# Hybrid encoder step, end of the FFN: x1 added into y by accumulating stores and on VectorE, conv states turned earlier

### What is the reference?

```python
x = x + rms_norm(mix, norm_g[1])                 # x1
h2 = rms_norm(x, norm_g[2])
gate, val = jnp.split(h2 @ w_up, 2, axis=-1)     # d_model 1024, d_ff 3072
gate_c, ffn_conv_new = causal_dwconv(gate, ffn_conv_h, ffn_conv_w, ffn_conv_b)
f = (jax.nn.gelu(gate_c) * val) @ w_down
x = x + rms_norm(f, norm_g[3])                   # y
return x, (..., ffn_conv_new)                    # last two gate rows of each stream
```

### Which lines change?

x1 is no longer stored in a scratch tensor but straight in y. For tiles 0 to 5 GpSimd adds the normalised FFN rows to it by a DMA store that accumulates in DRAM. For tiles 6 to 8 SyncE reads x1 back from y, VectorE adds it, and SyncE stores the sum; the last tile goes in two halves of 512 columns. The transposes of the conv states move from between the down products to behind the up products of the last group, into banks 6 and 7; ScalarE copies the rows out there, and GpSimd stores them after its first accumulating store. ScalarE also takes one square root of a constant ahead of the down products.

```diff
-            sp.dma_start(x1_back[:, :, :], x1_dram.rearrange("(c p) d -> p c d", p=P)).then_inc(x1_loaded, 16)
-            for t in range(NT):
-                sp.wait_ge(y_final, t + 1)
-                sp.dma_start(rows_of(yp, ys, t), f_acc[:, t, :]).then_inc(y_stored, 16)
-            sp.wait_ge(y_stored, 16 * NT)
+            sp.dma_start(x1_back[:, 0:NPT - NACC, :], tile_rows(yp, NACC, NPT - NACC)).then_inc(x1_loaded, 16)
+            sp.dma_start(x1_back[:, NPT - NACC, :], ys).then_inc(x1_loaded, 16)
+            finals = 0
+            for t in range(NACC, NT):
+                for cols in last_columns(t):
+                    finals += 1
+                    sp.wait_ge(y_final, finals)
+                    sp.dma_start(rows_of(yp, ys, t)[:, cols], f_acc[:, t, cols]).then_inc(y_last, 16)
+            sp.wait_ge(y_last, 16 * finals)
...
-                pool.dma_start(x1_dram[t * P:(t + 1) * P, :], x1[:, :]).then_inc(x1_stored, 16)
+                pool.dma_start(rows_of(yp, ys, t), x1[:, :]).then_inc(x1_stored, 16)
...
-            pool.wait_ge(x1_loaded, 16)
-            for t in range(NT):
+            pool.wait_ge(x1_stored, 16 * NT)
+            for t in range(NACC):
                 pool.wait_ge(f_normed, t + 1)
-                pool.tensor_tensor(f_acc[:, t, :], f_acc[:, t, :], x1_back[:, t, :], ALU.add).then_inc(y_final, 1)
-            pool.wait_ge(ffn_rows_ready, 6)
-            pool.dma_start(o["ffn_conv_p"]..., ffn_rows[0:FH, :]).then_inc(stored, 16)
-            pool.dma_start(o["ffn_conv_s"]..., ffn_rows[FH:18, :]).then_inc(stored, 16)
-            pool.wait_ge(stored, 16 * 8)
+                pool.dma_start(rows_of(yp, ys, t), f_acc[:, t, :], accum_op=ALU.add).then_inc(y_stored, 16)
+                if t == 0:
+                    pool.wait_ge(ffn_rows_ready, 6)
+                    for c0, part in ((0, state_rows_low), (2048, state_rows_high)):
+                        ... # two stores each
+            pool.wait_ge(y_stored, 16 * NACC)
+            pool.wait_ge(stored, 16 * 10)
...
             def ffn_group(g, more):                                     # ScalarE
                 for c in range(FG):
                     ffn_tile(g * FG + c, c)
+                    if not more and c == 0:
+                        act.wait_ge(w_lo_ready, R_FFN + 6 * NG)
+                        state_rows_out(0)
+                        state_rows_out(1)
+                    if not more and c == FG - 1:
+                        state_rows_out(4)
+                        act.activation(stat[:, TMP:TMP + 1], stat[:, EPSC:EPSC + 1], ACT.Sqrt)
+                        state_rows_out(5)
                     ffn_hi(g * FG + c, c)
+                    if not more and c == 0:
+                        state_rows_out(2)
+                        state_rows_out(3)
...
             for t in range(NT):
-                for c in range(6):
-                    if t == (7 + c) // 2:
-                        state_rows_out(c)
                 act.wait_ge(added, 18 * NG + 2 * t + 2)
...
-                dve.scalar_tensor_tensor(f_acc[:, t, :], f_acc[:, t, :], inv, gains[:, 0, :],
-                                         ALU.mult, ALU.mult).then_inc(f_normed, 1)
+                if t < NACC:
+                    dve.scalar_tensor_tensor(f_acc[:, t, :], f_acc[:, t, :], inv, gains[:, 0, :],
+                                             ALU.mult, ALU.mult).then_inc(f_normed, 1)
+                    return
+                dve.wait_ge(x1_loaded, 32)
+                for cols in last_columns(t):
+                    out = f_acc[:, t, cols]
+                    step(dve.scalar_tensor_tensor(out, out, inv, gains[:, 0, cols], ALU.mult, ALU.mult))
+                    dve.tensor_tensor(out, out, x1_back[:, t - NACC, cols], ALU.add).then_inc(y_final, 1)
...
             def turn_states(c):                                         # TensorE
-                pe.wait_ge(added, NG * 18 + (c + 1))
+                if c == 0:
+                    pe.wait_ge(added, (NG - 1) * 18 + 18)
+                if c >= 2:
+                    pe.wait_ge(ffn_rows_ready, c - 1)
                 for k in range(4):
-                    last = turn(PS[0:18, bank_of(8 + c), k * P:(k + 1) * P], ffn_state[:, 4 * c + k, :])
+                    last = turn(PS[0:18, 6 + c % 2, k * P:(k + 1) * P], ffn_state[:, 4 * c + k, :])
...
                         up_product(c, half, range(3)).then_inc((gate_done, val_done)[half], 1)
+                        if is_last and (c, half) == (0, 0):
+                            turn_states(0)
+                            turn_states(1)
+                        if is_last and (c, half) == (0, 1):
+                            turn_states(2)
+                            turn_states(3)
+                        if is_last and (c, half) == (1, 0):
+                            turn_states(4)
+                if is_last:
+                    pe.wait_ge(fconv_ready, FT)
+                    turn_states(5)
+                    pe.wait_ge(ffn_rows_ready, 5)
...
                 for q in range(8):
+                    if is_last and q == 1:
+                        pe.wait_ge(ffn_rows_ready, 6)
...
                 for q in range(8):
-                    if is_last and q == 7:
-                        turn_states(0)
                     down(g, q, [1])
                 for q in range(8, 18):
-                    if is_last and q - 7 < 6:
-                        turn_states(q - 7)
-                    if is_last and q - 8 < 6:
-                        pe.wait_ge(ffn_rows_ready, q - 7)
                     pe.wait_ge(added, g * 18 + (18 + q - 7))
```

More of the change, by code:

```diff
@@ L52 @@
 BIG = 1e30
+NACC = 6
 START = 3e38
@@ L263, in encoder_step @@
         with ExitStack() as s:
-            x1_back = sb("x1_back", [P, NT, D], F32, s)
-            ffn_rows = sb("ffn_rows", [18, DFF], F32, s)
+            x1_back = sb("x1_back", [P, NT - NACC, D], F32, s)
             square3 = sb("square3", [P, D], F32, s)
@@ L327, in encoder_step @@
         state_rows = probs_t[:, 1, 512:1024]
+        state_rows_low = raw[0:18, :, :].rearrange("p a b -> p (a b)")
+        state_rows_high = gains[0:18, 1, :]
         PS = ctx.enter_context(nc.psum_tensor("PS", [P, 8, 512], F32))
-        x1_dram = nc.dram_tensor("x1_scratch", [T, D], F32, kind="Internal").ap()
         cum_dram = nc.dram_tensor("cum_scratch", [H, SEQ], F32, kind="Internal").ap()
@@ L461, in encoder_step @@
         y_final = sem("y_final")
+        y_last = sem("y_last")
         ffn_turned = sem("ffn_turned")
@@ L500, in keys_of, with last_columns @@
             return (kt_f if st[0] == "kf" else kt_b)[:, st[1] % 2, cols], w
+        def last_columns(t):
+            return [slice(0, D)] if t < NT - 1 else [slice(0, 512), slice(512, D)]
         def turned_x(t):
@@ L727, in _ @@
                         pool.memset(f_acc[:, q // 2, (q % 2) * 512:(q % 2 + 1) * 512], 0.0).then_inc(added, 1)
-            pool.wait_ge(x1_loaded, 16)
-            for t in range(NT):
+            pool.wait_ge(x1_stored, 16 * NT)
+            for t in range(NACC):
                 pool.wait_ge(f_normed, t + 1)
-                pool.tensor_tensor(f_acc[:, t, :], f_acc[:, t, :], x1_back[:, t, :], ALU.add).then_inc(y_final, 1)
-            pool.wait_ge(ffn_rows_ready, 6)
-            pool.dma_start(o["ffn_conv_p"].rearrange("l b k c -> (l b k) c"), ffn_rows[0:FH, :]).then_inc(stored, 16)
-            pool.dma_start(o["ffn_conv_s"].rearrange("l b k c -> (l b k) c"), ffn_rows[FH:18, :]).then_inc(stored, 16)
-            pool.wait_ge(stored, 16 * 8)
+                pool.dma_start(rows_of(yp, ys, t), f_acc[:, t, :], accum_op=ALU.add).then_inc(y_stored, 16)
+                if t == 0:
+                    pool.wait_ge(ffn_rows_ready, 6)
+                    for c0, part in ((0, state_rows_low), (2048, state_rows_high)):
+                        w = part.shape[1]
+                        pool.dma_start(o["ffn_conv_p"].rearrange("l b k c -> (l b k) c")[:, c0:c0 + w], part[0:FH, :])\
+                            .then_inc(stored, 16)
+                        pool.dma_start(o["ffn_conv_s"].rearrange("l b k c -> (l b k) c")[:, c0:c0 + w], part[FH:18, :])\
+                            .then_inc(stored, 16)
+            pool.wait_ge(y_stored, 16 * NACC)
+            pool.wait_ge(stored, 16 * 10)
         @block.scalar
@@ L978, in ffn_hi, with state_rows_out @@
                 act.activation(f_hi[:, c, :], gate_pad[:, FH:FH + T], ACT.Copy).then_inc(f_hi_ready, 1)
+            def state_rows_out(c):
+                act.wait_ge(ffn_turned, c + 1)
+                part, c0 = (state_rows_low, c * 512) if c < 4 else (state_rows_high, (c - 4) * 512)
+                act.activation(part[:, c0:c0 + 512], PS[0:18, 6 + c % 2, :], ACT.Copy).then_inc(ffn_rows_ready, 1)
             def ffn_group(g, more):
```

### What did one profiled run look like?

The page is one execution under the profiler, slowest core; times in us unless marked ns, Lnnn a source line. Parts: engine busy times, 40 slices in busy tenths (PEclk is TensorE's granted clock), DMA queues, the critical chain, the costliest instruction groups (busy, mean ns, idle before and its releaser), DMA issues.

```text
span 1501.3 us, 20856 instructions
## 1 busy us (share of the span) xinstructions
PE 1443.9 (96%) x8598; PEld 1310.3 (87%) x8598; DVE 715.2 (48%) x1196; ACT 465.1 (31%) x679; POOL 90.9 (6%) x129
## 2 busy tenths in 40 slices
PE   6999999989998999999999999999999999999994
PEld 6999988956776889999999999999999999999983
DVE  6433640167676555544444444353535353535346
ACT  6353341166566434312121212121212121212123
POOL 3000002122000011000000000000000000000006
PEclk9999999999999999999999999999999999999997
DMA  6210222225304233211111111011101010102033
GB/s 212 85 29 29 82 88 95 74 81 183 126 11 155 86 104 114 57 48 44 41 48 36 53 30 55 29 56 28 56 28 56 28 56 28 56 28 70 0 126 132
DMA packets 80006, 102.89 MB, mean 69 GB/s; under 512 B 3592, under 2 KB 63237, under 8 KB 79806
## 3 DMA queue, kind: packets, MB, share of 16 engines
q1 hardware_dynamic: 71744, 73.43, 15.7%
q0 software_dynamic: 8208, 28.69, 5.5%
HBM read 85.52 MB, written 16.58 MB: 68 GB/s over the span
## 4 chain that ended last, share of the span: by engine, by line
PE 93%; DVE 3%; ACT 2%; DMA 1%; issue 0%; POOL 0%; SPq 0%; ACTq 0%; DVEq 0%
PE PS L1436 50%; PE PS L1764 19%; PE PS L1505 7%; PE PS L1731 7%; PE PS L1426 4%; PE PS L1572 2%; PE PS L1665 2%; PE PS L1511 1%; DVE f_acc L1409 1%; PE PS L1595 1%; DVE act_lo L1018 0%; PE PS L1680 0%; DVE f_acc L1382 0%; DMA gains<-in_norm_g 0%; ACT w_hi L751 0%
## 5 line engine op out<-in xcount | busy, mean ns | idle before, releaser
L1436 PE MATMUL PS<-act_hi,w_hi 128*128 128x384 f32 x1152 | 208.4, 334 | 0.0
L1436 PE MATMUL PS<-act_lo,w_hi 128*128 128x384 f32 x1152 | 207.9, 334 | 0.0
L1436 PE MATMUL PS<-act_hi,w_lo 128*128 128x384 f32 x1152 | 207.9, 334 | 0.0
L1436 PEld LDWEIGHTS PS<-act_hi,w_hi 128*128 128x128 f32 x1152 | 200.8, 188 | 0.9
L1436 PEld LDWEIGHTS PS<-act_lo,w_hi 128*128 128x128 f32 x1152 | 200.4, 188 | 0.0
L1436 PEld LDWEIGHTS PS<-act_hi,w_lo 128*128 128x128 f32 x1152 | 200.4, 188 | 0.0
L1382 DVE TENSOR_TENSOR f_acc<-f_acc,PS 128x512 f32<-128x512 f32 x216 | 145.7, 687 | 79.7 <-PE PS L1764 79.6
L1764 PE MATMUL PS<-w_hi,f_hi 128*128 128x512 f32 x432 | 169.3, 392 | 4.8 <-ACT ffn_rows L999 4.8
L1764 PE MATMUL PS<-w_hi,f_lo 128*128 128x512 f32 x432 | 168.8, 391 | 0.0
L1764 PE MATMUL PS<-w_lo,f_hi 128*128 128x512 f32 x432 | 168.8, 391 | 0.0
L921 ACT ACTIVATE w_hi<-raw 128x1024 fp32r<-128x1024 f32 x72 | 72.3, 1051 | 224.9 <-PE PS L1764 219.4
(11 more groups left out here) (326 smaller groups left out, 1953.0 us busy)
## 6 DMA issues: line engine op xcount, KB each, us to landing
raw<-in_w_up SPq DMA_DIRECT2D x48, 512.0 KB, 4.6
raw<-in_w_down SPq DMA_DIRECT2D x24, 512.0 KB, 3.9
raw<-in_w_in SPq DMA_DIRECT2D x18, 512.0 KB, 4.7
x_scratch<-x POOLq DMA_DIRECT2D x9, 512.0 KB, 5.3
x_back<-x_scratch SPq DMA_DIRECT2D x1, 4608.0 KB, 14.3
x_in<-in_x_prompt SPq DMA_DIRECT2D x8, 512.0 KB, 5.3
raw<-in_w_out SPq DMA_DIRECT2D x8, 512.0 KB, 3.7
x_res<-in_x_prompt SPq DMA_DIRECT2D x8, 512.0 KB, 4.4
```

The source lines that it names most:

```text
L1436: last = pe.matmul(PS[0:width, banks + c, 0:CW], w(wp, k), acts[ap][:, k, c * CW:(c + 1) * CW], start=(n == 0 and k == 0), stop=(n == 2 an ...
```

### How long did it take before?

| what | before |
|---|---|
| time, median of 3 runs (lowest to highest) | 1504.38 us (1501.41 to 1505.44) |
| the profiled execution: its time, its span | 1503.04 us, 1501.3 us |
| busy share of TensorE, VectorE, ScalarE, GpSimd | 96%, 48%, 31%, 6% |
| read of x1 from scratch, 4608 KB | 14.3 us from issue to landing |
| store of x1 to scratch by GpSimd, 512 KB each | 5.3 us from issue to landing |
| store of y by SyncE, 512 KB each | 2.6 us, the last one 2.7 us |
| stores of the conv rows (prompt, sample) by GpSimd | 3.5 us, 4.1 us |
| all packets of the software queue | 28.69 MB, 5.5% of 16 engines' span |

### Did it help?

Change in run time: -0.9%.

The changed kernel takes 1489.97 us (median; 1487.5 to 1492.69) against 1504.38 us before. The ratio, for which a fourth run of the kernel before (1500.39 us) counts as well and a fifth of 8167.8 us does not, is 0.991, 95% interval 0.9895 to 0.9924. The changed kernel's profiled execution has a span of 1488.3 us against 1501.3 us.

What follows compares the result with a forecast made beforehand. VectorE was to bound the end: from about 1458 us, 11.7, 13.3, 3.9 and 0.6 us bring it to about 1487.5 us; about 6 us more give a 1493.5 us span. Predicted time 1496 us, range 1490 to 1502.

Steps and rivals of the forecast that it cites:

- VectorE is the limit after the change: From VectorE's first addition on, VectorE sets the pace, since TensorE's products no longer wait for ScalarE; it ends about 1487.5 us.
- Moving the transposes costs 0.36 us a lot and brings the first addition to about 1458 us: Ahead of the down products, six lots at about 0.36 us each delay VectorE's first addition from 1455.7 to about 1458 us.
- GpSimd's additions lengthen VectorE's scalings: In the last tiles before the change, a scaling takes up to 3.39 us, against 1.28 us without GpSimd's additions beside it.
- VectorE needs 29.5 us from the first addition to the last: On VectorE: 18 additions 11.7 us, nine scalings with reciprocals 13.3, three additions of x1 3.9, steps 0.6.
- Some 6 us behind the last addition: At the end, storing half a tile: about 6 us for issue, landing and end, as behind the last issue before.
- The accumulating stores take 3 us each and have 13 us of slack: GpSimd's stores, at half the software queue's 347 GB/s, take 3 us a tile, with some 13 us of slack.
- The way to slower, stores of 9 us one after the other: Six accumulating stores of 9 us in sequence from 1462 us end at 1516 us; time about 1522 us; slower 0.08.

### Why was the prediction right, and too cautious?

The time, 1489.97 us, lies at the very edge of the forecast range (1490 to 1502 us, likeliest 1496); three of its five runs were below 1490 us. The direction and the mechanism were right, but two terms were too long and none was too short, so the range held only just. The change wins 12.4 us of the 51.9 us that the kernel before needed behind the last up product, in two parts. About 5 us are the end (7.7 us before, 2.6 us after): a last half tile through SyncE's queue in place of two stores through GpSimd's. About 7 us are the stretch before it, up to the last addition of x1 (44.1 us before, 36.8 us after), and there two limits lay one over the other: GpSimd's path, and TensorE's waits for ScalarE's copies of conv rows. Either alone keeps most of the loss:

- With the transposes moved and GpSimd still adding, the last addition of x1 came 45.1 us behind the last up product, no better than before. Part of that is the read of all of x1, which landed 16.3 us behind the last up product (14.4 us before), 5.1 us after GpSimd's first tile was ready. By an estimate GpSimd would otherwise have ended some 3 us sooner, at about 42 us: VectorE's last scaling ended at 1489.9 us in that run, two more scalings would have taken 0.75 us longer each, and an addition takes 2.34 us. So by this estimate GpSimd's additions alone keep some 5 us; no run parts them from the read.
- With the additions moved and the transposes left among the down products it came at 42.0 us. That kernel also leaves out the early square root: VectorE waited 1.5 us at its first scaling, behind ScalarE's load of a table, against 0.2 us in the changed kernel. So by an estimate from these two waits some 1.3 us of the 5.2 us that it lacks may be due to that, and not to the transposes; no run shows it apart, and the prediction had no term for it.

Step by step:

- *VectorE is the limit after the change.* Right. It was busy 4.93 of every 5 us from 1465 to 1480 us, and TensorE had finished 10 us before VectorE's last addition.
- *Moving the transposes costs 0.36 us a lot and brings the first addition to about 1458 us.* Right: 0.36 to 0.40 us a lot, and the first addition came at 1457.7 us, 8.9 us behind the last up product (1.9 us for the transposes ahead of it counted in) where 8.6 us were forecast.
- *GpSimd's additions lengthen VectorE's scalings.* Right, and shown apart: with only the additions put back on GpSimd a scaling went from 1.28 us to 2.0 us as soon as GpSimd began, the last took 3.17 us, while additions out of PSUM kept 1.27 us a pair. In the kernel before, a scaling that began 0.03 us behind a GpSimd addition of 2.34 us took 3.39 us and ended 1.1 us behind it. The Trainium skill, SBUF — State Buffer, section "Who interferes with whom", has a VectorE instruction with two SBUF inputs contend with a GpSimd instruction that reads SBUF, over ports that it calls an exclusive lock. The traces agree: a scaling has two inputs of a whole tile in SBUF, and that one of 3.39 us is its own 1.28 us behind most of GpSimd's 2.34 us; the additions out of PSUM, with one such input, stay as they were.
- *VectorE needs 29.5 us from the first addition to the last.* Too long by 1.5 us: 27.95 us by the timeline of the changed kernel. Durations of neighbouring rows overlap by some 0.08 us (two additions are listed with 1.28 us, the next instruction starts 1.20 us behind their start), so a sum of durations is too high.
- *Some 6 us behind the last addition.* This is the term that failed; it measured 2.6 us. The 6 us were read off an end with software stores, and most of that does not exist at an end by SyncE: with the conv rows stored last again, through GpSimd's queue, the changed kernel had 8.5 us there and took 1494.8 us. In the kernel before, storing them by SyncE instead cut the part behind the last addition from 7.7 to 4.8 us.
- *The accumulating stores take 3 us each and have 13 us of slack.* The rate was right (174 GB/s assumed, 175 and 183 GB/s in the two stretches in which they ran almost alone), but they lagged: six issued from 1462.6 to 1475.3 us, the last packet at about 1484 us, a median of 8.7 us to landing. So most of the slack was used up, but they did not set the end: VectorE's last addition ended at 1485.7 us, behind them. With the transposes put back among the down products VectorE's last addition came later behind them, and the part behind the last addition was 2.5 us, much the same.
- *The way to slower, stores of 9 us one after the other.* It did not come: 8.7 us is the time to landing, but several were under way at once.

The two mis-sized terms make up the difference: 1.5 us on VectorE and 3.4 us at the end are 4.9 us, and the forecast of 7.8 us less (1501.3 to 1493.5 us) with them is 12.7 us; 13.0 us less were measured between the spans, 12.4 us counted from the last up product.

### What carries over to other kernels?

Before valuing one half of a change, ask what bounds the stretch when it alone is made; here the stores that took over GpSimd's additions, the moved transposes and the early square root won the 7 us together; without the first nothing of it was won, without the other two 2 us. An end is priced by the queue that stores last, from a row of that queue, and the last stores on GpSimd's queue were worth moving ahead of the last compute (1489.97 us against 1494.8 us). Elementwise work of GpSimd beside VectorE can cost both (a scaling 2.0 us in place of 1.28, an addition on GpSimd 2.98 us in place of 2.34): read the duration of the same VectorE instruction with and without it before calling GpSimd free.

### What was not expected of the hardware?

- Behind the last packet of a store on GpSimd's queue 4.3 and 4.4 us passed with almost no activity on any view until the span ended (the kernel before, and the changed one with the conv rows stored last); behind the last packet of a store on SyncE's 0.8 to 1.7 us in the four other runs. What is done in that time the traces don't show.
- While the accumulating stores ran, the DMA engines were full (share 1.04 to 1.06 from 1465 to 1480 us) and moved 175 to 208 GB/s; plain stores of y moved about 400 GB/s in their busiest slices before. Two plain stores of y beside them landed in 4.9 us (median), not in 2.6.
- In the kernel before, TensorE's wait of 3.30 us cost more than itself: the granted clock was 1.00 from 1460 to 1465 us, in which TensorE was busy for 1.70 us, and 0.66 in the next 5 us, between its two levels (1.00 is 2.4 GHz, 0.50 is 1.2 GHz); products there start 0.43 us apart (1465.57, 1466.00) instead of 0.23. In the changed kernel with the transposes put back it fell again, to 0.76 from 1465 to 1470 us, behind a wait of 3.4 us; in the changed kernel, whose products follow one another without such a wait, it stayed at 1.00 until they ended.
